# A width-31 depthwise convolution on TensorE: 8 shifts of 16 channels, with even and odd times as separate output columns

## The diff under test

The convolution's layout changes. U is stored as its even times followed by its odd times. R2 holds 8 shifts of 16 channels for each of 8 channel groups (8 transfers of 16 partitions for each half block instead of 4 of 32). A column group of 32 columns computes 16 channels at an even and an odd time; 8 groups go in two halves of 4, each 4 passes of 256 columns. The results lie in accA by even and odd times, so a transpose of 128 of its columns gives channels of even and of odd tokens side by side; S1 therefore works on two tiles at once (8 transposes into two banks, statistics and normalization for the even and the odd rows), in the item A of the even-numbered tile. Tiles of the mixer and after are then the even or odd rows of 256 tokens, and their loads and the final stores take every second row. The bank rotation `mb` becomes a choice of the least recently marked of 3, 6 and 7. The boundary of the last half block's two column parts moves from 264 to 256.

```diff
-        mb = Rot((3, 6, 7))
+        class Spare:
+            def __init__(self):
+                self.used, self.n = {3: 0, 6: 0, 7: 0}, 0
+            def mark(self, *bks):
+                self.n += 1
+                for k in bks:
+                    self.used[k] = self.n
+            def __call__(self):
+                k = min(self.used, key=lambda k: (self.used[k], k))
+                self.mark(k)
+                return k
+        mb = Spare()
...
+        def prow(ap, t):
+            if t == 16:
+                return ap[2048:2048 + NS, :]
+            j = t // 2
+            return ap[256 * j:256 * j + 256, :].rearrange("(r f) d -> f r d", f=2)[t % 2]
...
             def rep_in(ch, p):
-                src = uscr[p].rearrange("(g c) t -> c g t", g=4)
-                for s_ in range(4):
-                    P.op("sp", lambda e, s_=s_: e.dma_start(out=R2[32 * s_:32 * s_ + 32, p, :, :], in_=src[:, :, s_:s_ + R2W]),
-                         reads=[("uscr", p)] + MC, writes=[("R2", p, s_)], dma="r2_%d_%d" % (p, s_))
+                src = uscr[p].rearrange("(g c) (f i) -> f c g i", g=8, f=2)
+                for o in range(8):
+                    P.op("sp", lambda e, o=o: e.dma_start(out=R2[16 * o:16 * o + 16, p, :, :],
+                                                          in_=src[o % 2][:, :, o // 2:o // 2 + R2W]),
+                         reads=[("uscr", p)] + MC, writes=[("R2", p, o)], dma="r2_%d_%d" % (p, o))
...
             def tD(ch, p):
                 bk = cb5()
 
                 def pe(e):
-                    for q in range(8):
-                        for g_ in range(4):
-                            ins = e.matmul(ps[32 * g_:32 * g_ + 32, bk * 512:(bk + 1) * 512],
-                                           lhsT=dgb[:, 0, q * 128 + 32 * g_: q * 128 + 32 * g_ + 32],
-                                           rhs=R2[:, p, g_, 4 * q: 4 * q + 512],
-                                           start=(q == 0), stop=(q == 7), tile_position=(0, 32 * g_))
+                    for hh in range(2):
+                        for q in range(4):
+                            for g_ in range(4):
+                                g = 4 * hh + g_
+                                ins = e.matmul(ps[32 * g_:32 * g_ + 32, bk * 512 + 256 * hh:bk * 512 + 256 * hh + 256],
+                                               lhsT=dgb[:, 0, (q * 8 + g) * 32:(q * 8 + g) * 32 + 32],
+                                               rhs=R2[:, p, g, 4 * q: 4 * q + 256],
+                                               start=(q == 0), stop=(q == 3), tile_position=(0, 32 * g_))
                     return ins
-                P.op("act", lambda e: e.activation(out=accA[:, p, ch, :], in_=bank(bk), func=AF.Identity, bias=cc(C_BA + ch)),
-                     reads=pst(bk) + ["cst", ME(p)], writes=[("accA", p, ch)])
+                for hh in range(2):
+                    P.op("act", lambda e, hh=hh: e.activation(
+                        out=accA[:, p, ch, 256 * hh:256 * hh + 256], in_=ps[:, bk * 512 + 256 * hh:bk * 512 + 256 * hh + 256],
+                        func=AF.Identity, bias=cc(C_BP + 2 * ch + hh)),
+                        reads=pst(bk) + ["cst", ME(p)], writes=[("accA", p, ch, hh)])
...
-            def S1(t):
-                n = tok(t)[1]
-                bk, m = mb(), mvcr()
...
+            def S1(t, pair=(6, 7)):
...
+                    bk, bks = pair[0], 2
+                    mb.mark(*[k for k in pair if k in mb.used])
+                    o = (t - u * 4) * 128 // 2
+                    srcs = [accA[:, par, ch, 256 * hh + o:256 * hh + o + 128] for ch in range(4) for hh in range(2)]
...
+                    ms = [mvcr(), mvcr()]
+                    for f in range(2):
+                        pv = ps[:, bk * 512:(bk + 2) * 512].rearrange("p (c f) -> p f c", f=2)[:, f, :]
+                        stats(n, pv, pst(bk, 2), ms[f])
+                        s1[t + f] = (pv, pst(bk, 2) + [("sttc", m) for m in ms], ms[f])
...
-            def A(i):
+            def A(i, pair=(6, 7)):
                 for k in at(i, 1):
                     S2(tl[k])
                 for k in at(i, 0):
-                    S1(tl[k])
-                    xslot[k] = load_xr(tl[k], spill(0, tl[k]), [("x1", tl[k])])
+                    if tl[k] % 2 == 0:
+                        S1(tl[k], pair)
+                    x1t = [("x1", q) for q in ((tl[k] // 2 * 2, tl[k] // 2 * 2 + 1) if tl[k] < 16 else (16,))]
+                    xslot[k] = load_xr(tl[k], prow(xsp[0], tl[k]), x1t)
...
             def early():
-                mb.i = 2 if cb5.items[cb5.i % 4] == 6 else 1
-                first()
+                first(pair=(4, 5) if cb5.items[cb5.i % 4] == 7 else (6, 7))
```

More of the change, by code:

```diff
@@ L41 @@
 C_WP = C_WB + 4 * KB
-NCST = C_WP + 128
-R2W = 540
+C_BP = C_WP + 256
+NCST = C_BP + 8
+R2W = 268
 class _Op:
@@ L199, in build_nc @@
     identd = din("ident", [128, 128])
-    estkd = din("estk", [128, 4, 32])
+    estkd = din("estk", [128, 16])
     uscr = nc.dram_tensor("uscr", [2, 128, UW], BF16).ap()
@@ L223, in build_nc @@
         cst = sb("cst", [128, NCST], F32)
-        E4 = sb("E4", [128, 4, 32], F32)
+        E16 = sb("E16", [128, 16], F32)
         dgb = sb("dgb", [128, 1, 8 * 128], BF16)
@@ L276, in build_nc @@
         U = c0.bf(2 * UW).rearrange("p (s t) -> p s t", s=2)
-        R2 = c0.bf(8 * R2W).rearrange("p (s g t) -> p s g t", s=2, g=4)
+        R2 = c0.bf(16 * R2W).rearrange("p (s g t) -> p s g t", s=2, g=8)
         lastU = c0.f32(4 * 30).rearrange("p (c t) -> p c t", c=4)
@@ L334, in tok, with two @@
             return (t * 128, 128) if t < 16 else (2048, NS)
+        def prow(ap, t):
[3 more added lines that the diff above has]
+            return ap[256 * j:256 * j + 256, :].rearrange("(r f) d -> f r d", f=2)[t % 2]
+        def two(ap):
+            return ap.rearrange("p (i f) -> p i f", f=2)
         def xtoks(tok0, n):
@@ L662, in down @@
                 if final and b == 1 and i == len(tl) - 1:
-                    ln_parts(slots[i], pairs[i], in_scale, eps, yp[t * 128:(t + 1) * 128, :])
+                    ln_parts(slots[i], pairs[i], in_scale, eps, prow(yp, t))
                     continue
@@ L675, in fin_tail @@
                     if final:
-                        (tok0, n) = tok(t)
-                        store_xr(t, slots[i], yp[tok0:tok0 + n, :] if t < 16 else ys[:, :])
+                        store_xr(t, slots[i], prow(yp, t) if t < 16 else ys[:, :])
                         return None
@@ L698, in gs @@
                 if b == 1 and p == 1:
-                    return [(tok0, 264, ((0, 264, 0),)), (tok0 + 264, 264, ((0, 248, 264), (248, NS, None)))]
+                    return [(tok0, 256, ((0, 256, 0),)), (tok0 + 256, 272, ((0, 256, 256), (256, NS, None)))]
                 return [(tok0, 512, ((0, 512, 0),))]
             def halves(name, o, m, p=None):
-                return [(name, h) if p is None else (name, p, h) for h in range(2) if (o < 264 if h == 0 else o + m > 264)]
+                return [(name, h) if p is None else (name, p, h) for h in range(2) if (o < 256 if h == 0 else o + m > 256)]
             def ME(p):
@@ L756, in tA @@
                 s1, s2 = sl
-                P.op("dve", lambda e: e.tensor_copy(out=U[:, p, 0:30], in_=haloU[:, ch, :]),
+                Ud = U[:, p, :].rearrange("c (f i) -> c i f", f=2)
+                P.op("dve", lambda e: e.tensor_copy(out=Ud[:, 0:15, :], in_=two(haloU[:, ch, :])),
                      reads=[("haloU", ch)] + MC, writes=[("Uh", p)])
-                P.op("dve", lambda e: e.memset(U[:, p, 542:UW], 0.0), reads=MC, writes=[("Uz", p)])
+                P.op("dve", lambda e: e.memset(Ud[:, 271:272, :], 0.0), reads=MC, writes=[("Uz", p)])
                 for (tok0, n, pieces) in gs(p):
@@ L770, in tA @@
                     for (lo, m, o) in pieces:
-                        dst, wt = (USb[:, ch, :], [("US", ch)]) if o is None else (U[:, p, 30 + o:30 + o + m], halves("U", o, m, p))
+                        dst, wt = (two(USb[:, ch, :]), [("US", ch)]) if o is None else \
+                            (Ud[:, 15 + o // 2:15 + (o + m) // 2, :], halves("U", o, m, p))
                         P.op("dve", lambda e, lo=lo, m=m, b2=b2, q=q, dst=dst: e.scalar_tensor_tensor(
-                            out=dst, in0=ps[:, b2 * 512 + lo:b2 * 512 + lo + m], scalar=cc(C_BIN + ch),
-                            in1=sgm[:, q, lo:lo + m], op0=ALU.add, op1=ALU.mult),
+                            out=dst, in0=two(ps[:, b2 * 512 + lo:b2 * 512 + lo + m]), scalar=cc(C_BIN + ch),
+                            in1=two(sgm[:, q, lo:lo + m]), op0=ALU.add, op1=ALU.mult),
                             reads=pst(b2) + [("sgm", q), "cst"] + MC, writes=wt)
-                        if has_s(p) and o == 264:
+                        if has_s(p) and o == 256:
                             P.op("dve", lambda e, b2=b2, q=q: e.scalar_tensor_tensor(
```

(105 more changed lines are left out.)

## The program it belongs to

```python
# one layer, D=1024, D_FF=2816, 8 x 2048 prompt tokens and 128 sample tokens
x = layer_norm(ALPHA * x + 0.5 * swiglu(x, f1_wg, f1_wu, f1_wd), ln_f1_g, ln_f1_b)
z = x @ w_in + b_in                                       # 2560 columns
a_val, a_gate, g_b, g_c, b_val = split(z)                 # 512 columns each
u  = a_val * sigmoid(a_gate)
ua = causal_depthwise(ctx_a, u, w_dw_a)                   # 31 taps, 512 channels
ua = silu(layer_norm(ua + b_dw_a, ln_conv_g, ln_conv_b))  # norm over the 512 channels
vb = causal_depthwise(ctx_b, g_c * b_val, w_dw_b)         # 3 taps
m  = concat([ua, g_b * vb]) @ w_o + b_o
x = layer_norm(ALPHA * x + m, ln_mix_g, ln_mix_b)
x = layer_norm(ALPHA * x + 0.5 * swiglu(x, f2_wg, f2_wu, f2_wd), ln_f2_g, ln_f2_b)
```

## The kernel as it stood

| | before |
|---|---|
| time, median of 3 runs | 1207.63 us (1206.55 to 1207.66) |
| the profiled execution | 1206.68 us, span of the slowest core 1205.1 us |
| TensorE (PE) matmul busy | 1190.8 us, 99% |
| weight load (PEld) busy | 644.3 us, 53% |
| VectorE (DVE), ScalarE (ACT), GpSimd (POOL) busy | 541.2, 239.4, 198.8 us |
| chain that ended last | 98% PE, 1% DMA |
| granted TensorE clock | 0.997 of full speed |

### Profiler output for the unedited kernel

One profiled execution on the slowest core, in us unless ns is written; L12 is line 12 of the kernel. 1 busy time (PEld: TensorE's weight loads), 2 busy tenths in 40 slices (PEclk: granted clock), 3 DMA queues, 4 the chain that ended last, 5 costly groups with the idle time before them and its releaser, 6 DMA issues.

```text
span 1205.1 us, 19901 instructions; the slowest of 8 cores (1203.3 to 1205.1 us)
## 1 busy us (share of the span) xinstructions
PE 1190.8 (99%) x7230; PEld 644.3 (53%) x7230; DVE 541.2 (45%) x905; ACT 239.4 (20%) x427; POOL 198.8 (16%) x310
## 2 busy tenths in 40 slices
PE   8999999999999999999999999999999999999997
PEld 4544444455555566555455555545444466666444
DVE  1213216654333455717854434364736532222366
ACT  1111110121122235321021222335320011111000
POOL 1111102311101012322211000023412110000111
PEclk9999999999999999999999999999999999999999
DMA  9798876767657428995246656438993245443032
GB/s 137 122 209 136 148 140 150 147 148 124 113 100 138 102 68 166 196 221 149 101 121 116 108 102 125 110 88 170 191 201 138 93 101 84 77 71 88 21 110 105
DMA packets 61680, 151.75 MB, mean 126 GB/s; under 512 B 7760, under 2 KB 21392, under 8 KB 61568
## 3 DMA queue, kind: packets, MB, share of 16 engines
q0 software_dynamic: 32192, 80.26, 42.9%
q1 hardware_dynamic: 29392, 70.22, 18.3%
HBM read 202.79 MB, written 28.70 MB: 192 GB/s over the span
## 4 chain that ended last, share of the span: by engine, by line
PE 98%; DMA 1%; DVE 0%; issue 0%; DVEq 0%; ACT 0%; POOL 0%; ACTq 0%; POOLq 0%
PE ps L554 51%; PE ps L618 24%; PE ps L712 12%; PE ps L967 5%; PE ps L822 2%; PE ps L429 1%; DMA sb_ring<-wgu 1%; PE ps L636 1%; PE ps L936 1%; PE ps L905 1%; PE ps L624 0%; PE ps L1162 0%; DVEq L166 0%; ACT sb_mv L514 0%; PE ps L959 0%
## 5 line engine op out<-in xcount | busy, mean ns | idle before, releaser
L554 PE MATMUL ps<-sb_xB,sb_ring 128*128 128x352 bf16 (+1 forms) x2112 | 319.6, 310 | 0.0
L554 PE MATMUL ps<-sb_xA,sb_ring 128*128 128x512 bf16 (+1 forms) x1472 | 312.8, 371 | 4.1 <-DMA sb_ring<-wgu 3.6
L561 DVE TENSOR_TENSOR sb_hT<-sb_sg,ps 128x352 bf16<-128x352 f32 (+3 forms) x224 | 128.8, 576 | 415.2 <-PE ps L554 400.2
L618 PE MATMUL ps<-sb_RW,sb_hT 128*128 128x512 bf16 x1364 | 297.0, 379 | 0.0
L554 PEld LDWEIGHTS ps<-sb_xB,sb_ring 128*128 128x128 bf16 x2112 | 205.8, 98 | 107.8 <-issue 2.1
L554 PEld LDWEIGHTS ps<-sb_xA,sb_ring 128*128 128x128 bf16 x1472 | 143.5, 98 | 160.2 <-issue 6.8
L618 PEld LDWEIGHTS ps<-sb_RW,sb_hT 128*128 128x128 bf16 x1364 | 132.9, 98 | 158.1 <-issue 0.2
L559 ACT ACTIVATE sb_sg<-ps 128x352 f32<-128x352 f32 (+3 forms) x224 | 113.6, 507 | 499.7 <-PE ps L554 455.7
L367 POOL DMA_DIRECT2D sb_ring<-wgu x88 | 48.7, 554 | 460.3 <-PE ps L554 434.3
L459 POOL TENSOR_SCALAR sb_mv<-sb_mv 128x1 f32<-128x1 f32 (+1 forms) x50 | 43.7, 875 | 350.4 <-DVE sb_mv L457 350.4
L451 DVE SCALAR_TENSOR_TENSOR sb_xr<-sb_xr,ps 128x1024 f32<-128x1024 f32 x47 | 57.3, 1219 | 98.5 <-PE ps L618 77.7
(11 more groups left out here) (94 smaller groups left out, 613.0 us busy)
## 6 DMA issues: line engine op xcount, KB each, us to landing
sb_ring<-wgu POOLq DMA_DIRECT2D x88, 512.0 KB, 7.3
sb_RW<-wd POOLq DMA_DIRECT2D x33, 512.0 KB, 13.1
sb_wring<-win POOLq DMA_DIRECT2D x40, 256.0 KB, 5.6
sb_RW<-uscr SPq DMA_DIRECT2D x64, 135.0 KB, 6.1
sb_xr<-xp SPq DMA_DIRECT2D x16, 512.0 KB, 9.3
x1s<-sb_xr SPq DMA_DIRECT2D x16, 512.0 KB, 3.9
sb_xr<-x1s SPq DMA_DIRECT2D x16, 512.0 KB, 9.2
x2s<-sb_xr SPq DMA_DIRECT2D x16, 512.0 KB, 8.8
```

The lines of the kernel that those rows point to most:

```text
L554: ins = e.matmul(bank(bk, n), lhsT=ring[:, s, c:c + 128], rhs=xcol(k, tok0, n), start=(k == 0), stop=(k == KC - 1))
L561: P.op("dve", lambda e: e.tensor_tensor(out=hT[:, f, l0:l0 + n], in0=sg[:, q, :n], in1=bank(bu, n), op=ALU.mult), reads=[("sg", q)] + pst( ...
L618: ins = e.matmul(ps[:n, (yb + h) * 512:(yb + h + 1) * 512], lhsT=hT[:, f, l0:l0 + n], rhs=wd[:, f, h * 512:(h + 1) * 512], start=(f == 0), ...
```

## Expected

The prediction took TensorE to bound the kernel, busy 1190.8 of 1205.1 us. Its sum was 1207.6 - 14 (convolution) + 7 (bank waits) = 1200.6, stated as 1200.5 us, with 1193 to 1206 us as the range.

## On the chip

The kernel needs nearly the same time, 0.17% less.

| | before | after |
|---|---|---|
| time, median of 16 runs each | 1207.39 us | 1205.1 us |
| ratio, after to before | | 0.9983 (95% interval 0.9976 to 0.999) |
| span of the middle core (median of 8) in the profiled execution | 1204.3 us | 1201.8 us |
| PE busy | 1190.8 us | 1179.2 us |
| DVE busy | 541.2 us | 594.9 us |

The kernel became faster by 0.17%, about 2 us (0.9983 of 1207.39 us is 1205.3 us). TensorE is busy for 11.6 us less, but a good part of that it now spends waiting. One of the 16 runs after took 1386.83 us, with the granted clock at 0.85 on the four cores of one die; the ratio leaves it out.

A forecast was written before the change was run, and what follows sets the result against it.

The forecast's parts named there:

- two large terms: In the mixer: 14 us less convolution matmul time, and 7 us given back by TensorE waiting for PSUM banks.
- a shorter convolution: In the mixer: 512 matmuls of 256 columns instead of 512 columns take 15.1 us, not 29.5; 14 us taken as gain.
- a new wait of TensorE for a PSUM bank: Third item A of each unit: S1 waits for S2's four SiLU evictions, about 1.8 us, four times; 7 us given back.
- the class that it gave 0.08: Whole kernel: time within 0.2% of before, chance 0.08; faster by over 0.2% had 0.86, slower by over 0.2% 0.06.
- the smaller transfers of R2: Loads of R2 for the convolution: the 128 smaller transfers lie off the path; nothing in the sum for them.
- I take 14: Convolution: 14.4 us gone at 29.5 ns a matmul, taken as 14 because weights are 32 columns wide, not 16.
- a delay of S1b: ScalarE in the mixer: statistics of two tiles in a row delay S1b some 1.5 us, mostly covered by up projections.
- The route by which the time was to rise: Up projections wait some 2 us for SiLU in each of eight pairs, 16 us; about 1210 us; slower by over 0.2%: 0.06.

## Afterwards

### Why the prediction was right in its two large terms and three times too large

The time was forecast at 1200.5 us, 7.1 us less, and came out at 1205.1 us, about 2 us less. The direction and the causes of both large terms were right: a shorter convolution, and a new wait of TensorE for a PSUM bank. The size of the gain was missed. The time lies inside the range given, 1193 to 1206 us, but only at its upper end, and no term of the sum led there. The prediction gave 0.86 to a gain of over 0.2%; the gain of 0.17% (0.10 to 0.24%) falls into the class that it gave 0.08.

**The main cause of the small gain, as forecast: a shared PSUM bank.** The halved convolution takes 12.0 us from TensorE, and 7.6 us of that come back at one place. S2 (the transposes back, before SiLU) takes the least recently marked of three banks, which in the third item of each unit is bank 6 or 7, and in the same item the transposes of S1, now for a pair of tiles, need both. TensorE then waits 1.75 us for S2's four SiLU evictions, four times. The prediction read this off the order of the marks and the timeline of before, and put it at 7 us; the profile has 7.0 us in four waits on every core, and 7.6 us by start times. Putting S2 in bank 3 in these items took the waits away and 7.9 us off the two mixers; putting the shared bank into the old kernel added the same four waits, 7.8 us in the mixers and 8.8 us to the time (1216.52 us).

**The step that failed: the smaller transfers of R2 were put off the path, and the convolution's term was "I take 14".** The prediction sized a matmul at 29.5 ns, from the sample tokens' down projection, with only the weights' width as a doubt. That rate was right: with one semaphore for the eight transfers of a half block the 512 matmuls take 15.1 us to the next matmul, 29.5 ns each. From 28.8 us before, by start times (29.5 us busy, which the prediction started from), that is 13.7 us. What was wrong was the sentence that the 128 smaller transfers of R2 lie off the path. Their data come in time, but each of them has its own semaphore, and TensorE's queue goes through eight waits ahead of each call; they start 0.11 us apart and so outlast the 0.87 us of matmuls of the call before. Between two calls in a row that leaves a hole in the weight loads of about 0.3 us, which matmuls of 512 columns behind four waits did not have, nor do those of 256 columns behind four (15.2 us in all). The eight waits cost 1.6 us in the convolution (core 1; 1.4 us on core 6), so its term was -12.0 us and not -14 us; with one semaphore the mixers together took 1.2 us less, as 0.3 us came back in the input projections behind.

**The terms that were missing: 2.0 us in small waits.** The writes of U and of the second group's result, interleaved by even and odd times, take VectorE 1.78 and 2.07 us in the mean instead of 0.57 and 0.64 us. The prediction said nothing of them. Nearly all of these 54 us lie off the path, but in the second mixer the input projections lose 1.0 us; with plain writes that is gone, though too small to show in the time (ratio 0.9983 both). Another 1.0 us stands with the second mixer's up projections. It stays with plain writes and with S2 in bank 3, and is absent when the convolution alone is halved. With it go two waits for ScalarE's normalization of a pair (S1b), 0.7 us of a transpose that needs a bank and 0.2 us of S2's. The prediction named a delay of S1b, as "mostly covered", and put nothing into its sum for it; by this reading about 1.0 us was not covered, because a pair holds its two banks longer than a single tile did. That reading was not tried by an edit of its own.

**The sum.** Forecast: -14 + 7 = -7 us. Measured in the mixers: -12.0 (convolution) + 7.6 (the four waits) + 0.1 (the rest of the transposes) + 1.0 (input projections) + 1.0 (up projections) = -2.3 us, against -2.2 us in all, and the middle core's span fell by 2.5 us. With S2 in bank 3, one semaphore and plain writes together the mixers take 546.4 us, which is what the terms add up to. The route by which the time was to rise (up projections waiting 2 us for SiLU in each of eight pairs) did not occur: the only wait of an up projection for an eviction in the profile after is one of 0.5 us, which the profile before has too.

**What stays open.** In the changed kernel one core of eight waited 2.8 us for the weights of the down projection behind the first mixer; with S2 in bank 3 five cores waited 0.2 to 3.5 us, and with all three edits three cores 2.5 to 2.9 us and one 0.8 us. The kernel before, and that with the halved convolution alone, whose mixers are shorter still, had no such wait, nor had the changed kernel with one semaphore alone or plain writes alone. The last load is issued 11.2 to 11.4 us ahead of the down projection in all of them; only its landing differs (19.2 to 25.2 us from issue in the kernel before, 20.7 to 28.5 us with S2 in bank 3). Why it lands later there isn't settled. The loads that now take every second row were not tried alone. This wait is why bank 3 brought the time only to 1201.55 us, while its undisturbed cores have spans 8 to 9 us under those of the changed kernel.

### What to carry to other kernels

When a step starts to take two buffers where it took one, follow who else takes them between its turns, with the order within one item of work: "least recently used" over three banks still hands out half of a pair just before the pair is needed. When one transfer is cut into several, count the semaphores that the consumer's queue has to go through, above all when its own work for each call gets shorter: give transfers that are always awaited together one semaphore. And size a gain by the stage, from start times, so that a new wait shows as a line of its own and not as a share of a busy engine.

### What the runs showed of the hardware that was not expected

A matmul pass on four column groups of 32 starts every 216 ns at 512 columns and every 109 ns at 256 columns, so the four groups side by side cost what one matmul of that width costs. The Trainium skill ("TensorE: Matmul & The Clock Gate", section "Wait — 56ns, not 53.3ns?") gives columns divided by 2.4 GHz plus about 2.5 ns for back-to-back matmuls at the full clock, which is 215.8 and 109.2 ns; this trace agrees.

VectorE's operation that reads PSUM in f32 and writes 128x512 bf16 in an interleaved order (inner pair 544 bytes apart, outer step 2 bytes) took 2.55 us for U and 2.49 us for the second group's result (pair 512 bytes apart), against 0.75 us for both when written plainly from the same operands: 3.3 to 3.4 times as long. For 128x256 it was 1.38 and 1.44 us against 0.48 us. (The means 1.78 and 2.07 us above mix these shapes with smaller ones.)

A stop of TensorE can cost more than its length. In the run with S2 in bank 3, one semaphore and plain writes together, core 2 stood 2.5 us for weights in the down projection behind the first mixer, ran again from 536.84 us, and had a granted clock of 0.50 from 537.70 to 541.11 us; there its matmuls of 512 columns started 427 ns apart, before and behind it 216 ns. Its down projection took 85.4 us to the next stage where a core without the wait took 81.0 us, 4.4 us for a stop of 2.5 us. With S2 in bank 3 alone, core 4 stood 3.5 us, had the clock at 0.50 in the same way and lost 5.3 us, while core 2 stood 3.4 us with the clock at 1.00 and lost 3.6 us. In the changed kernel core 5 stood 2.8 us at the same place with the clock at 1.00, and lost 3.0 us. Of the 32 stops of 1.75 us that the shared bank caused in the old kernel, two were followed by a clock of 0.50, which cost 1.7 us more each; of the 32 in the changed kernel none was. What decides it isn't shown. The Trainium skill ("TensorE: Matmul & The Clock Gate", section "What's actually happening") knows only the two levels 1.2 and 2.4 GHz. This trace agrees: the stretch at 0.50 is the level of 1.2 GHz, and the granted clocks of 0.77 and 0.89 that the profile gives core 2 for 535 to 540 and 540 to 545 us are means over a part at 0.50 and a part at 1.00.
